# SSD scan: norm sums and roots in the state product's PSUM bank, scores ahead of the output products

### Which function is being tuned?

```python
def ssd_chunk_scan(x, bm, cm, dt, a_head, state, with_outputs):
    la = dt * a_head
    def step(h, inp):
        xc, bc, cc, dtc, lac = inp
        acum = jnp.cumsum(lac, axis=-1)
        a_end = acum[..., -1]
        w = jnp.exp(a_end[..., None] - acum) * dtc
        h_new = jnp.exp(a_end)[..., None, None] * h + jnp.einsum('bhs,bhsp,bhsn->bhpn', w, xc, bc)
        seg = jnp.exp(jnp.where(tri, acum[..., :, None] - acum[..., None, :], -jnp.inf))
        scores = jnp.einsum('bhtn,bhsn->bhts', cc, bc) * seg * dtc[..., None, :]
        y = (jnp.einsum('bhts,bhsp->bhtp', scores, xc)
             + jnp.exp(acum)[..., None] * jnp.einsum('bhtn,bhpn->bhtp', cc, h))
        return h_new, y
    ...

def finish(y, xs, p):                       # y: both directions added
    y = (y + d_skip.astype(f32)[:, None] * xs).reshape(bsz, n, SSD_WIDTH)
    return rms_norm(y * jax.nn.silu(p['ssd_z'].astype(f32)), norm_g).astype(p['ssd_z'].dtype)
```

### Which lines change?

The norm's sum and its roots stand in bank 6, columns 0 to 255, beside the state product. TensorE issues the next block's scores as soon as this block's are read (`s_PT`), ahead of the output products. The sum comes behind the same waits as the output products and waits for `s_H` of the block; the state product of the following block waits for `s_fin`. VectorE multiplies by the gate (`dve_s_u`) ahead of the four norm products.

```diff
--- before.py
+++ after.py
@@ -800,10 +800,8 @@
         sq, _ = nsum[(l, i)]
         nt = s_norm_tiles(l)[i][1] * 128
         pe.wait_ge(*at("s_sq", l, i))
-        if i > 0:
-            pe.wait_ge(*at("s_fin", l, i - 1))
         for m in range(4):
-            mm = pe.matmul(ps[5][:, 256:256 + nt], lhsT=ones_b, rhs=sq[:, m, :], start=m == 0, stop=m == 3)
+            mm = pe.matmul(ps[6][:, 0:nt], lhsT=ones_b, rhs=sq[:, m, :], start=m == 0, stop=m == 3)
         mm.then_inc(*sig("s_sm", l, i))
 
     def s_order(l):
@@ -859,10 +857,12 @@
                 pe_s_L(pe, l, n + 1, 1, rev[n + 1])
                 if n > 0:
                     pe.wait_ge(*at("s_H", l, 1, n - 1))
+                if n - 4 in ends:
+                    pe.wait_ge(*at("s_fin", l, ends[n - 4]))
                 pe_s_dH(pe, l, 1, n, c, ps[6], 256, xwb)
             pe.wait_ge(*at("s_PT", l, n))
-            if n - 3 in ends:
-                pe_s_sum(pe, l, ends[n - 3])
+            if n + 1 < NB:
+                pe_s_S(pe, l, n + 1, rev[n + 1])
             pe.wait_ge(*at("s_Cw", l, n))
             if n > 0:
                 pe.wait_ge(*at("s_hc", l, n - 1))
@@ -870,13 +870,15 @@
                 pe.wait_ge(*at("s_u", l, n - 1))
             else:
                 pe.wait_ge(*at("s_hb", l, 0, NB - 2))
+            if n - 3 in ends:
+                if n + 1 < NB:
+                    pe.wait_ge(*at("s_H", l, 1, n))
+                pe_s_sum(pe, l, ends[n - 3])
             pe_s_y(pe, l, n, c)
-            if n + 1 < NB:
-                if n - 3 in ends:
-                    pe.wait_ge(*at("s_fin", l, ends[n - 3]))
-                pe_s_S(pe, l, n + 1, rev[n + 1])
         for n in (NB - 3, NB - 2, NB - 1):
             if n in ends:
+                if n - 2 in ends:
+                    pe.wait_ge(*at("s_fin", l, ends[n - 2]))
                 pe_s_sum(pe, l, ends[n])
 
     def keys_of(tb):
@@ -1373,7 +1375,7 @@
         dve.wait_ge(*at("s_rs", l, i))
         for m in range(4):
             o_ = yT[:, 4 + m, b0 * 128:(b0 + nb) * 128]
-            fin = dve.scalar_tensor_tensor(out=o_, in0=ps[5][:, 256:256 + nb * 128], scalar=convp[:, 28 + m:29 + m], in1=o_, op0=ALU.mult, op1=ALU.mult)
+            fin = dve.scalar_tensor_tensor(out=o_, in0=ps[6][:, 0:nb * 128], scalar=convp[:, 28 + m:29 + m], in1=o_, op0=ALU.mult, op1=ALU.mult)
         fin.then_inc(*sig("s_fin", l, i))
 
     def dve_ssd(dve, l):
@@ -1419,9 +1421,9 @@
             if n + 1 < NB:
                 dve_s_H(dve, l, 1, n, ps[6], 256)
                 dve_s_Cw(dve, l, n + 1, rev[n + 1])
+            dve_s_u(dve, l, n, c)
             if n - 3 in ends:
                 dve_s_fin(dve, l, ends[n - 3])
-            dve_s_u(dve, l, n, c)
             if n + 1 < NB:
                 dve_s_PT(dve, l, n + 1)
         for n in (NB - 3, NB - 2, NB - 1):
@@ -1768,8 +1770,8 @@
     def act_s_rs(act, l, i):
         nt = s_norm_tiles(l)[i][1] * 128
         rs = nsum[(l, i)][1]
-        act.activation(out=rs[:], in_=ps[5][:, 256:256 + nt], func=AF.Ln, bias=EPS, scale=1.0 / 512)._wait_ge(*at("s_sm", l, i)).then_inc(*sig("s_ln", l, i))
-        act.activation(out=ps[5][:, 256:256 + nt], in_=rs[:], func=AF.Exp, scale=-0.5)._wait_ge(*at("s_ln", l, i)).then_inc(*sig("s_rs", l, i))
+        act.activation(out=rs[:], in_=ps[6][:, 0:nt], func=AF.Ln, bias=EPS, scale=1.0 / 512)._wait_ge(*at("s_sm", l, i)).then_inc(*sig("s_ln", l, i))
+        act.activation(out=ps[6][:, 0:nt], in_=rs[:], func=AF.Exp, scale=-0.5)._wait_ge(*at("s_ln", l, i)).then_inc(*sig("s_rs", l, i))
 
     def act_ssd(act, l):
         rev, off, ends = s_order(l)
```

### What did one profiled run look like?

The page is one execution under the profiler, slowest core; times in us unless marked ns, Lnnn a source line. Parts: engine busy times, 40 slices in busy tenths (PEclk is TensorE's granted clock), DMA queues, the critical chain, the costliest instruction groups (busy, mean ns, idle before and its releaser), DMA issues.

```text
span 2836.0 us, 42287 instructions; the slowest of 8 cores (2813.4 to 2836.0 us)
## 1 busy us (share of the span) xinstructions
PE 2378.6 (84%) x14602; PEld 1211.4 (43%) x14602; DVE 1621.7 (57%) x2784; ACT 1265.8 (45%) x2306; POOL 633.6 (22%) x606
## 2 busy tenths in 40 slices
PE   3788868777678999999995977687776799999998
PEld 3434655434124445554442445453331144444444
DVE  1344877656733566566655437776575445666665
ACT  3554765565683521111135547645557824111112
POOL 1022542555600000000000323425564000000000
PEclk7778989888899999999997989898888999999999
DMA  9440950003305435543402203200033051221202
GB/s 200 165 59 13 93 46 1 9 1 46 45 1 148 54 58 86 74 57 49 61 30 92 37 12 24 16 1 8 1 45 45 1 150 29 45 45 30 45 16 119
DMA packets 167099, 145.76 MB, mean 51 GB/s; under 512 B 59052, under 2 KB 145196, under 8 KB 166640
## 3 DMA queue, kind: packets, MB, share of 16 engines
q0 software_dynamic: 140976, 83.56, 23.5%
q1 hardware_dynamic: 25920, 59.49, 6.2%
HBM read 200.37 MB, written 26.21 MB: 80 GB/s over the span
## 4 chain that ended last, share of the span: by engine, by line
PE 59%; DVE 11%; issue 11%; ACT 9%; POOL 5%; DMA 3%; DVEq 0%; POOLq 0%; ACTq 0%; SPq 0%
PE ps L1018 16%; PE ps L1005 15%; PE ps L987 6%; PE ps L736 4%; PE ps L485 4%; ACT X_PTa L1841 2%; PE ps L956 2%; POOL X_at L1948 2%; DMA Y_wm<-w_mod 1%; DVE Ym_mPT L1290 1%; PE ps L420 1%; DVE W_ntmp L1134 1%; PE ps L630 1%; DVE X_mh L1304 1%; ACT H_hT L1588 1%
## 5 line engine op out<-in xcount | busy, mean ns | idle before, releaser
L1018 PE MATMUL ps<-Y_hid,Y_yT 128*128 128x512 bf16 (+1 forms) x2304 | 494.4, 371 | 20.9 <-DVE X_xT L1525 20.9
L1868 ACT ACTIVATE Y_rl<-ps 128x512 f32<-128x512 f32 (+1 forms) x288 | 164.2, 573 | 716.8 <-PE ps L1005 704.4
L1005 PE MATMUL ps<-H_hT,Y_yT 128*128 128x512 bf16 (+1 forms) x2304 | 481.7, 367 | 2.3 <-DVE X_xT L1484 2.3
L1525 DVE SCALAR_TENSOR_TENSOR X_xT<-ps,C_modp,X_xT 128x512 f32<-128x512 f32 (+1 forms) x576 | 405.4, 720 | 70.6 <-PE ps L1018 34.3
L1507 DVE TENSOR_TENSOR Y_hid<-Y_rl 128x512 bf16<-128x512 f32 (+1 forms) x288 | 189.8, 663 | 316.0 <-ACT Y_rl L1868 315.4
L1018 PEld LDWEIGHTS ps<-Y_hid,Y_yT 128*128 128x128 bf16 x2304 | 225.7, 99 | 266.0 <-issue 30.5
L1005 PEld LDWEIGHTS ps<-H_hT,Y_yT 128*128 128x128 bf16 x2304 | 225.3, 98 | 247.1 <-issue 3.2
L987 PE MATMUL ps<-Y_yT,W_wo 128*128 128x512 bf16 (+1 forms) x864 | 182.7, 375 | 9.9 <-DVEq L396 9.7
L1841 ACT ACTIVATE X_PTa<-ps 128x1024 bf16<-128x1024 f32 x160 | 156.7, 1018 | 44.7 <-PE ps L947 25.4
L485 PE MATMUL ps<-H_hT,W_mw 128*128 128x512 bf16 (+1 forms) x640 | 147.7, 397 | 34.2 <-DVE W_graw L1173 27.5
L2102 POOL DMA_DIRECT2D Y_yT<-w_up x16 | 14.2, 887 | 635.3 <-PE ps L987 329.5
(11 more groups left out here) (278 smaller groups left out, 4257.5 us busy)
## 6 DMA issues: line engine op xcount, KB each, us to landing
xs_scratch<-X_xT SPq DMA_DIRECT2D x8, 2048.0 KB, 7.9
X_xT<-xs_scratch SPq DMA_DIRECT2D x8, 2048.0 KB, 21.2
Y_yT<-w_up POOLq DMA_DIRECT2D x16, 1024.0 KB, 9.9
Y_yT<-w_down POOLq DMA_DIRECT2D x32, 512.0 KB, 7.2
W_wm<-w_mod POOLq DMA_DIRECT2D x12, 1024.0 KB, 9.4
Y_xin<-x SPq DMA_DIRECT2D x16, 512.0 KB, 8.9
W_mw<-w_in POOLq DMA_DIRECT2D x8, 1024.0 KB, 15.3
out<-W_xo SPq DMA_DIRECT2D x16, 512.0 KB, 2.8
```

What stands on the lines that cost most here:

```text
L1005: mm = pe.matmul(ps[fc][:, 0:n], lhsT=wu[sl % 2][:, k, fc * 128:(fc + 1) * 128], rhs=hT[:, k, s0:s0 + n], start=k == 0, stop=k == 7)
L1018: mm = pe.matmul(ps[4 + i % 3][:, 0:n], lhsT=wd[sl % 2][:, 4 * (c // 4) + fc, (c % 4) * 128:(c % 4 + 1) * 128], rhs=hid[s % 2][:, fc, 0:n] ...
L1525: dve.scalar_tensor_tensor(out=xT[:, c, s0:s0 + n], in0=ps[4 + i % 3][:, 0:n], scalar=modp[l][:, 40 + c, j:j + 1], in1=xT[:, c, s0:s0 + n] ...
L1868: act.activation(out=rl[fc % 2][:, 0:n], in_=ps[fc][:, 0:n], func=AF.Relu)._wait_ge(*at("f_up", l, s, fc)).then_inc(*sig("f_rl", l, s, fc))
```

### How fast was the old version?

| | us |
|---|---|
| median of 3 runs | 3025.25 |
| lowest and highest | 2826.53, 3125.41 |
| profiled execution, its own time | 2837.55 |
| profiled execution, span of the slowest core | 2836.0 |

### What happened to the run time?

The edit saved 0.65% of the run time.

| | before | changed |
|---|---|---|
| median of 5 runs each, us | 2826.53 | 2883.42 |
| lowest, highest | 2825.68, 3125.41 | 2807.56, 3071.34 |
| ratio to before | | 0.9935, interval 0.9906 to 0.9964 |
| profiled execution, its own time | 2837.55 | 2808.19 |
| span of the slowest core | 2836.0 | 2806.6 |

In some executions of either kernel the cores of one die take some per cent longer at a lower clock (the 2883.42 us here is such a one, and the 3025.25 us of before lies 7% above that kernel's 2826), so the medians don't compare, and the ratio leaves such executions out. It says 0.65% faster, some 18 us.

A forecast was written before the change was run, and what follows sets the result against it. No engine is full; a ring of waits paces the two block loops. A net 1.7 to 2.4 us, 13 times, gives 22 to 31 us; with a little for clock, 3025.25 - 30, so 2995 us, range 2785 to 3085.

The forecast's parts named there:

- the wait: Block loops: TensorE's next scores wait for four norm products in every second block; 13 waits, 41.0 us, taken away.
- the price of the wait: Block loops: without the wait, ScalarE's second large exponential starts 2.1 to 2.8 us earlier, near 594.3 to 595.0.
- "a little" for the lower clock: TensorE after the idle time: a little added for matmuls at lower granted clock, bringing the gain to 30 us.
- the sum's wait for the state addition: Norm sum shares the addition's bank and waits for it; ScalarE's root and following exponential move back some 0.4 us.
- 13 pairs: Two block loops: the net gain of 1.7 to 2.4 us was counted 13 times, 22 to 31 us.
- the prediction's net of up to 2.4: Per wait in the block loops: 2.1 to 2.8 us earlier, less some 0.4, leaves 1.7 to 2.4 us.
- The base: Whole kernel: 3025.25 us, from which 30 us were taken; three earlier runs spread from 2826.53 to 3125.41.
- The case for slower: Block loops: freed time taken back, later sum (0.4 us, 13 times) and output products (0.3, 33 times) stay: 3040 us; slower 0.05.
- the ring: Block loops: repeating chain of waits through ScalarE and GpSimd that paces the blocks; could take the freed time back.

The follow-up runs named there:

- the filled kernel: The kernel before, with 28 matmuls that nobody reads put into each of TensorE's 13 waits, the wait kept: 2806.20 us, ratio 0.9931 (0.9915 to 0.9947).

### Why the prediction came out as it did

It said 30 us less, from 3025.25 to 2995 us. The gain was 20.5 us in the two block loops and 0.9935 (0.9906 to 0.9964) of the whole, about 18 us. In what follows a pair is two blocks, from one norm sum to the next, as the norm comes with every second block; each core has 11 whole pairs.

**The main cause of the gain is TensorE's clock.** Before, TensorE idled 3.2 us in every second block of the loops, waiting for the four norm products, and the granted clock fell to 1.2 GHz for a spell at the end of that wait or right behind it: 0.79 of full speed over a pair of 16.0 us, 0.89 over one of 15.2. In the pairs of 16 us the decay products there took 0.61 us, not 0.39, and ScalarE's exponentials wait for them. With the wait kept and 28 useless matmuls put into it, the clock stayed at 1.00, a pair took 13.62 us instead of 15.56, and the two loops took 243.9 us instead of 268.4. The change itself came to 247.9. Without the wait, the pairs that ran at full clock took 13.17 us (9 of 88 in the changed kernel, 65 of 88 with ten useless matmuls added to each pair of it). So of the 1.87 us that a pair gained, 0.45 is what the change is worth at full clock (5 us in 11 pairs): 1.3 won at the wait, less 0.9 taken back, 0.7 by the sum's later start and 0.2 by GpSimd's addition and weighting (4.1 us, 3.9 in the filled kernel). The remaining 1.4 us (about 15.6 us) is clock: before had 1.94 us a pair to lose to it (15.56 - 13.62), the changed kernel still loses 0.52 (13.69 - 13.17). It isn't that the slow spells are gone: over the first loop's pairs on core 3 the granted clock went from 0.83 to 0.87, some 32 to some 21 us at half clock. They are shorter, and they mostly miss the decay products: of the 1408 of these in the 88 pairs of all cores, 625 took over 0.5 us before, 141 in the changed kernel and none in the filled one. The split takes single pairs at full clock for all pairs; it is not a run of the whole kernel at full clock.

**Right: the wait was on the path that sets the end.** The prediction saw that the scores' wait for the norm products held ScalarE's exponentials and GpSimd's addition. With this wait alone put back into the changed kernel the loops took 283.6 us, from 247.9, and the whole kernel 1.0059 (1.0043 to 1.0075) of before.

**Wrong in its reason: the price of the wait.** The prediction read, on one pair, that ScalarE's second large exponential of the next block could start 2.1 to 2.8 us earlier because TensorE starts its decay products earlier, and then added "a little" for the lower clock. The size was near (2.85 us measured on average from the end of Square to that exponential), but the pair that it read, of 16 us, was one with half clock on its decay products. With the clock at full speed the same stretch took 3.37 us with the wait and 2.05 without: 1.3 us is what starting earlier brings, and the rest is the clock, which the prediction had put in as a small extra.

**Wrong in size: the sum's wait for the state addition.** The prediction put the sum's later start at 0.4 us, the length of the addition; it came to 0.96 on average. The addition starts 0.16 us behind the state product, lasts 0.42, and the sum starts 0.25 behind its end; before, the sum had followed the product by 0.15. That makes 0.68, and every full-clock pair shows it (0.60 to 1.28 us behind GpSimd's weighting). In the second loop it grew to 1.8 us, as there the state product itself started later, behind TensorE's decay products, some of which ran at half clock (0.61 us). The Trainium skill, in "PSUM — Partial Sum Buffer", section "PSUM bank collisions raise a hardware error", says to guard PSUM by bank and quadrant, not by address, and so gives the reason for this wait between disjoint columns; no run here shows a collision, only the price of the guard.

**Wrong in count: 13 pairs.** There are 13 waits but 11 pairs whose next sum comes earlier. Behind the last wait of each loop nothing was won: 13.4 us to the last sum before, 13.4 after. With 11 times 2.85 less 0.96 the sum is 20.8 us; with 13 times the prediction's net of up to 2.4 it was up to 31.

**The base was wrong.** 3025.25 us was a median of three runs that lay 300 us apart. Five runs of the same kernel give 2826.53. A gain worked out from the trace belongs on the trace's own time (2837.55), and 2995 us stood above both kernels' usual times. The stated range, 2785 to 3085, held the time only because it was that wide; it says nothing for the mechanism.

**The case for slower** (the ring takes the freed time back, the later sum and the later output products stay on it) didn't come true, though the later sum did stay on it, at 0.96 us a pair. With the wait kept, the new bank and orders made the loops 15 us longer than before (283.6 against 268.4).

The Trainium skill, in "TensorE: Matmul & The Clock Gate", section "HAM oscillation — how this bites in real kernels", tells of a loop in which waits for DMA send every burst of matmuls back to half rate. By that rule a filled wait should win time though the wait itself stays. The trace agrees, with waits for another engine instead of DMA: 0.79 to 0.89 with the wait, 1.00 with it filled, 24.5 us of 268.4.

### What carries over to other kernels?

Before pricing a wait of TensorE that recurs, compare the matmul durations right behind it with those elsewhere: a wait that lowers the clock costs again on the products behind it, and filler matmuls in the wait tell the two apart in one run (here 24.5 us of the loops came back with the wait still there). Read the clock on every core: of the eight here, one answered the ten fillers otherwise than the other seven. Cut the repeating ring at its links and count the rounds that have another round behind them; the gain comes that often, not as often as the wait. After a wait is gone, look for the next instruction that holds back others issued behind it on its engine: here the norm's logarithm stood in front of exponentials that don't need it, and moving it behind them brought the kernel to 0.9851 (0.9833 to 0.9869) of before.

### What did the runs show of the hardware?

- 28 useless matmuls a pair made the pairs shorter: 15.56 to 13.62 us, clock 1.00.
- The changed kernel's longest single wait of TensorE in the pair shown was 1.80 us, and the clock still fell to half for a spell in nearly every pair (79 of 88; 0.87 in the one shown). With the bank alone changed, two pairs with the same 1.80 us of idling stood side by side on core 3, one at 0.88 and one at 1.00. So the length of the wait alone doesn't decide. With pairs of 11.2 us and no filler the clock stayed at 1.00.
- What a slow spell costs depends on what it covers: without the wait, pairs at 0.87 or 0.88 took 13.3 to 14.3 us, against 13.17 at full clock.
- Ten fillers a pair in the changed kernel cut that idling from 1.80 to 0.55 us and brought 65 of 88 pairs to full clock, from 9. On core 3 five of the six pairs of the first loop stayed at 0.87 to 0.90, while the other cores had three to five of their six at 1.00. Why that core differs stays open.
